# The expert loop of a hybrid encoder: the steps of two engines and the loading queue put in another order

## The diff under test

The same instructions are issued; only their order and the order of the waits changes, on ACT, DVE and SP. The order of PE and POOL is the same. On ACT and DVE the split of u for part n+2 is put ahead of the gelu and the gate multiply of part n, and the split of the next part's v ahead of the split of w. SP waits for its buffers one by one in the order in which DVE's new program frees them, so that u of part n+4 is loaded between v of part n+2 and v of part n+3. The diff, cut; `v_hi`, `gelu`, `w_hi`, `v_lo`, `gated` and `w_lo` are new names for the steps that stood in the loops, with the same waits:

```diff
@@ SP
-            def ahead(g, e, last):
...
-                sp.wait_ge(ulo, n + 1)
-                load_u(0 if last and e >= GROUP - 2 else n + 2, e % 2)
-                if not (last and e >= GROUP - 2):
-                    sp.wait_ge(vlo, n + 1)
-                    load_v(n + 2, e % 2)
-                    sp.wait_ge(wo, n + 3)
-                    load_g(n + 2, e % 2)
...
+            def ahead(g, last, stores):
+                n = g * GROUP
+                v_after(n + 0, 0)
+                for e in range(GROUP):
+                    if e == GROUP - 1 and not last:
+                        g_after(n + e, e % 2)
+                    if not last or e < 2:
+                        u_after(n + e + 2, e % 2, last)
+                    if e < GROUP - 1 and (not last or e < 2):
+                        g_after(n + e, e % 2)
+                    if e + 1 < GROUP and (not last or e + 1 < 2):
+                        v_after(n + e + 1, (e + 1) % 2)
+                    if stores:
+                        store_gates(n + e + 1)
+
+            u_after(0, 0)
+            u_after(1, 1)
...
@@ ACT
             with act.Fori(0, NG) as g:
...
+                act.wait_ge(om, g * NO + 1)
+                v_hi(g, 0)
+                for e in range(GROUP - 1):
+                    act.wait_ge(am, n + e + 2)
+                    u_hi(n + e + 2, e % 2)
+                    gelu(n + e, e)
+                    v_hi(g, e + 1)
+                    w_hi(n + e, e)
+                gelu(n + GROUP - 1, GROUP - 1)
+                u_hi(n + GROUP + 1, 1)
+                w_hi(n + GROUP - 1, GROUP - 1)
...
@@ DVE
             with dve.Fori(0, NG) as g:
+                n = g * GROUP
+                v_lo(n, 0)
+                for e in range(GROUP - 1):
+                    u_lo(n + e + 2, e % 2)
+                    gated(g, n + e, e)
+                    v_lo(n + e + 1, e + 1)
+                    w_lo(n + e, e)
+                gated(g, n + GROUP - 1, GROUP - 1)
+                u_lo(n + GROUP + 1, 1)
+                w_lo(n + GROUP - 1, GROUP - 1)
                 for e in range(GROUP):
...
+                    row_product(g, e)
```

More of the change, by code:

```diff
@@ L1882, in _, with u_after, v_after, g_after @@
                 load_g(n, n)
-            def ahead(g, e, last):
-                n = g * GROUP + e
+            def u_after(n, slot, dummy=False):
                 sp.wait_ge(ulo, n + 1)
-                load_u(0 if last and e >= GROUP - 2 else n + 2, e % 2)
-                if not (last and e >= GROUP - 2):
-                    sp.wait_ge(vlo, n + 1)
-                    load_v(n + 2, e % 2)
-                    sp.wait_ge(wo, n + 3)
-                    load_g(n + 2, e % 2)
-            for n in range(FIRST):
-                if n == GROUP:
+                load_u(0 if dummy else n + 2, slot)
+            def v_after(n, slot):
+                sp.wait_ge(vlo, n + 1)
+                load_v(n + 2, slot)
+            def g_after(n, slot):
+                sp.wait_ge(wo, n + 3)
+                load_g(n + 2, slot)
+            def ahead(g, last, stores):
[14 more added lines that the diff above has]
+            u_after(1, 1)
+            for g in range(FIRST // GROUP):
+                if g == 1:
                     sp.wait_ge(g_out, 32)
-                ahead(n // GROUP, n % GROUP, False)
-                store_gates(n + 1)
+                ahead(g, False, True)
             sp.wait_ge(g_out, 16 * (FIRST + 1))
             with sp.Fori(FIRST // GROUP, NG - 1) as g:
[L1902 to L1905, removed]
+                ahead(g, False, False)
+            ahead(NG - 1, True, False)
             for i in range(2):
@@ L1964, in _, with v_hi, gelu, w_hi @@
             u_hi(1, 1)
-            with act.Fori(0, NG) as g:
[L1966 to L1983, removed]
+            def v_hi(g, e):
+                act.wait_ge(v_in[e % 2], g * 32 + (e // 2) * 16 + 16)
+                act.copy(vh[:, e], vr[:, e % 2]).then_inc(vho, 1)
+            def gelu(n, e):
+                act.wait_ge(am, n + 2)
+                act.wait_ge(wlo, n + 1)
+                act.activation(w[:, e % 2], PS[:, 2 + e % 2, 0:DTOK], ACT.Gelu_apprx_tanh).then_inc(ge, 1)
+            def w_hi(n, e):
+                act.wait_ge(wo, n + 3)
+                act.copy(wh[:, e], w[:, e % 2]).then_inc(who, 1)
+            with act.Fori(0, NG) as g:
+                n = g * GROUP
[10 more added lines that the diff above has]
+                w_hi(n + GROUP - 1, GROUP - 1)
+                act.wait_ge(rd, n + GROUP)
                 act.activation(rg[:], ra[:], ACT.Gelu_apprx_tanh).then_inc(rge, 1)
@@ L2017, in _, with v_lo, gated, w_lo @@
             u_lo(1, 1)
-            with dve.Fori(0, NG) as g:
-                for e in range(GROUP):
[L2020 to L2034, removed]
+            def v_lo(n, e):
+                dve.wait_ge(vho, n + 1)
+                dve.tensor_tensor(vl[:, e], vr[:, e % 2], vh[:, e].bitcast(F32), ALU.subtract).then_inc(vlo, 1)
+            def gated(g, n, e):
+                dve.wait_ge(ge, n + 3)
+                dve.wait_ge(g_in[e % 2], g * 32 + (e // 2) * 16 + 16)
+                dve.tensor_tensor(w[:, e % 2], w[:, e % 2], gt[:, e % 2], ALU.mult).then_inc(wo, 1)
+            def w_lo(n, e):
+                dve.wait_ge(who, n + 1)
+                dve.tensor_tensor(wl[:, e], w[:, e % 2], wh[:, e].bitcast(F32), ALU.subtract).then_inc(wlo, 1)
+            with dve.Fori(0, NG) as g:
+                n = g * GROUP
+                v_lo(n, 0)
[7 more added lines that the diff above has]
+                w_lo(n + GROUP - 1, GROUP - 1)
+                for e in range(GROUP):
+                    row_product(g, e)
                 dve.wait_ge(rge, g + 1)
```

## The program it belongs to

```
u = peer_u[eb]                                   # the chosen experts' rows, 1024 wide
a = gelu(einsum('thkd,td->thk', u, xb))
wgt = a * gb                                     # gb: the gates of the chosen experts
out = einsum('thk,thkd->td', wgt, peer_v[eb])    # added to x
```

## The kernel as it stood

| | |
|---|---|
| median of 3 runs | 5006.38 us (5004.93 to 5008.29) |
| the profiled execution, its own time | 5007.78 us |
| span of the profiled execution, first to last instruction | 5006.0 us |
| busy share of the span: PE, DVE, ACT, POOL | 84%, 63%, 35%, 28% |
| granted clock of the matrix engine, mean over the span | 0.921 of full speed |
| expert stage, first layer: first u matmul to the end of the last v matmul | 1289.35 to 2494.76 us |
| expert stage, second layer | 3781.10 to 4986.90 us |

### One profiled run, no edit

How to read it: one execution, slowest core, us unless ns; L and a number is a source line. 1 busy time by engine, 2 the same in 40 slices (tenths; PEclk the granted TensorE clock), 3 DMA queues, 4 the chain that set the end, 5 groups by cost and what they waited for, 6 DMA issues and landing times. The chain is left out here.

```text
span 5006.0 us, 64200 instructions
## 1 busy us (share of the span) xinstructions
PE 4198.0 (84%) x21706; PEld 3734.1 (75%) x21706; DVE 3155.8 (63%) x5125; ACT 1736.2 (35%) x2506; POOL 1391.9 (28%) x992
## 2 busy tenths in 40 slices
PE   8869798646799999999897797886467999999997
PEld 6669677546688888888776796775466888888887
DVE  3464334599677777777735543336896777777776
ACT  2242222109543343333322322221094334334333
POOL 0143101155322322322201531112553232232231
PEclk9989899879899999999998898998798999999999
DMA  3100212105877777777531003120058777777775
GB/s 116 47 9 1 101 59 72 34 1 131 249 261 244 242 251 242 251 246 243 198 104 42 9 1 110 64 67 26 1 140 270 247 245 251 244 247 249 239 249 196
DMA packets 458568, 750.34 MB, mean 150 GB/s; under 512 B 241232, under 2 KB 278864, under 8 KB 458192
## 3 DMA queue, kind: packets, MB, share of 16 engines
q1 hardware_dynamic: 384720, 480.40, 29.5%
q0 software_dynamic: 73728, 268.47, 15.8%
HBM read 696.35 MB, written 52.43 MB: 150 GB/s over the span
## 5 line engine op out<-in xcount | busy, mean ns | idle before, releaser
L123 PE MATMUL banks<-act_hi,exp_uT_hi 128*128 128x384 f32 x2048 | 742.8, 363 | 183.6 <-DVE exp_uT_lo L1994 183.6
L1913 POOL DMA_INDIRECT exp_u_gathered<-in_peer_u,row_experts x256 | 390.3, 1525 | 1601.3 <-DVE exp_row_a L1999 1532.3
L124 PE MATMUL banks<-act_hi,exp_uT_lo 128*128 128x384 f32 x2048 | 732.7, 358 | 0.0
L125 PE MATMUL banks<-act_lo,exp_uT_hi 128*128 128x384 f32 x2048 | 732.4, 358 | 0.0
L124 PE MATMUL banks<-exp_v_hi,exp_w_lo 128*128 128x512 f32 x1536 | 598.4, 390 | 0.0
L123 PE MATMUL banks<-exp_v_hi,exp_w_hi 128*128 128x512 f32 x1536 | 598.1, 389 | 0.0
L125 PE MATMUL banks<-exp_v_lo,exp_w_hi 128*128 128x512 f32 x1536 | 597.7, 389 | 0.0
L123 PEld LDWEIGHTS banks<-act_hi,exp_uT_hi 128*128 128x128 f32 x2048 | 416.2, 203 | 208.1 <-DVE exp_uT_lo L1994 205.6
L124 PEld LDWEIGHTS banks<-act_hi,exp_uT_lo 128*128 128x128 f32 x2048 | 416.4, 203 | 2.4
L125 PEld LDWEIGHTS banks<-act_lo,exp_uT_hi 128*128 128x128 f32 x2048 | 415.2, 203 | 0.0
L1972 ACT CAST exp_v_hi<-exp_v_raw 128x1024 fp32r<-128x1024 f32 x256 | 268.0, 1047 | 355.1 <-PE banks L125 354.7
(11 more groups left out here) (386 smaller groups left out, 8295.8 us busy)
## 6 DMA issues: line engine op xcount, KB each, us to landing
exp_uT_raw<-in_peer_uT SPq DMA_DIRECT2D x260, 512.0 KB, 4.2
exp_v_raw<-in_peer_v SPq DMA_DIRECT2D x256, 512.0 KB, 4.3
exp_gates<-dense_gates SPq DMA_DIRECT2D x256, 192.0 KB, 2.7
win_project_raw<-in_w_in SPq DMA_DIRECT2D x32, 1024.0 KB, 5.5
dense_gates<-gate_block SPq DMA_DIRECT2D x6, 4096.0 KB, 20.7
wkv_project_raw<-in_w_xkv SPq DMA_DIRECT2D x16, 1024.0 KB, 5.0
wpq_project_raw<-in_peer_wq SPq DMA_DIRECT2D x16, 1024.0 KB, 5.1
dense_gates<-last_gates SPq DMA_DIRECT2D x4, 4096.0 KB, 20.7
```

The costliest lines, as they stand in the source:

```text
L123: pe.matmul(out, lhs[0], rhs[0], start=first, stop=False)
L124: pe.matmul(out, lhs[1], rhs[0], start=False, stop=False)
L125: return pe.matmul(out, lhs[0], rhs[1], start=False, stop=last)
L1913: pool.indirect_dma_start(out, None, table, bass.IndirectOffsetOnAxis(SL.row_idx[:, slot:slot + 1], 0)).then_inc(done, 16)
```

## Measured

New time over old: 0.951, so faster.

The changed kernel takes 4760.01 us (median of 4 runs, 4757.88 to 4763.35), the kernel before 5005.66 beside it (4 runs, 5003.36 to 5008.29): a ratio of 0.951, with a 95% interval of 0.9493 to 0.9526. The forecast was 4758. The profiled execution took 4763.35 us, with a span of 4761.5.

The account below looks back on a forecast made before the run. Bound: the matrix engine, losing time to u2's wait for DVE's low piece and a slower clock. Groups of 33.30 us and the ends save 124.0 and 124.3 a layer, 248.3 off 5007.8; median 1.4 lower: 4758 us, range 4744 to 4800.

Parts of the forecast that it names:

- The laying out of one group: New group's steps and deadlines on all engines, from old durations: no wait of the matrix engine, 33.30 us a group.
- u2's later dependence: Of u2's low piece and the bank emptied by u0's gelu, the later is now the gelu, done at 7.24.
- u2's room: Third u part of a group on the matrix engine, due 8.48: the gelu it needs is done 1.2 us early.
- some 3: DVE's work in a group: fits in 33.30 us with some 3 us left at its tightest place.
- The clock: Matrix engine's slower clock after u2's wait in groups 1 to 31: 46 us of a layer's gain, waits being 76.
- the floor: A group whose matrix engine never waits takes 33.30 us; this excludes a gain above 4.07 us.
- a late landing: SP's load for the next u0, landing after 5.9 us: delays only that u0, due 20 us later.
- The first group: Group 0 of each layer: u2's cast no longer stands behind the gate multiply; 1.2 us taken, between none and 2.76.
- u2's two dependences: u2 needs its low piece, ready at 6.86, and its bank emptied by u0's gelu, done at 7.24; due 8.48.
- Groups 1 to 31: 31 × 33.30 = 1032.3 us a layer against 1154.4 and 1154.7: gains of 122.1 and 122.4.
- the stage's end: After the last group of a stage: gains the 0.7 us of DVE's tail.
- Rival 4: Some step stands behind the same event as before: groups stay at 37.24 us, kernel 5006 us; chance 0.02.

Follow-up runs that it names:

- experiments 6 and 7: Kernel after, with one and two more casts on ACT ahead of the first gelu in each group: 4769.39 us (ratio 0.952) and 4825.09 us (0.9635).
- experiment 3: Kernel before, with 14 matmuls whose result is not used put ahead of u2 in each group: 4934.27 us, ratio 0.9852.
- Experiment 1: The change's new order of splits on ACT and DVE alone, SP's loads ordered as in the kernel before: 5332.22 us, ratio 1.0638 to the kernel before.
- Experiment 2: The change's new order of SP's loads alone, ACT and DVE as in the kernel before: 5005.5 us, ratio 0.9993 to the kernel before.

## Afterwards

### Why the prediction was right, and which of its terms were off

**The group, step by step.** Timelines of ACT and of DVE after, in the same group as above, which answer to the earlier trace rows:

```profile
1704.41 1.28 ACT L1983 ACT_TABLE_LOAD   x1 [8.45 <-PE banks L125]
1705.71 1.05 ACT L1983 CAST exp_v_hi<-exp_v_raw 128x1024 fp32r<-128x1024 f32 x1
1708.66 1.05 ACT L1977 CAST exp_uT_hi<-exp_uT_raw 128x1024 fp32r<-128x1024 f32 x1 [1.91 <-PE banks L125]
1709.73 1.28 ACT L1988 ACT_TABLE_LOAD   x1
1711.03 0.49 ACT L1988 ACTIVATE exp_w<-banks 128x384 f32<-128x384 f32 x1
...
1717.14 1.05 ACT L1977 CAST exp_uT_hi<-exp_uT_raw 128x1024 fp32r<-128x1024 f32 x1 [0.81 <-PE banks L125]
```

```profile
1709.75 1.23 DVE L2018 TENSOR_TENSOR exp_uT_lo<-exp_uT_raw,exp_uT_hi 128x1024 fp32r<-128x1024 f32 x1 [1.73 <-ACT exp_uT_hi L1977]
...
1714.10 1.22 DVE L2018 TENSOR_TENSOR exp_uT_lo<-exp_uT_raw,exp_uT_hi 128x1024 fp32r<-128x1024 f32 x1
...
1724.38 1.22 DVE L2023 CUSTOM_DVE_ANT_0 exp_u_gathered<-exp_u_gathered,rows 128x1024 f32<-128x1024 f32 x1
...
1736.59 1.88 DVE L2038 TENSOR_TENSOR residual<-banks,residual 128x512 f32<-128x512 f32 x3
1740.11 1.23 DVE L2044 TENSOR_TENSOR exp_v_lo<-exp_v_raw,exp_v_hi 128x1024 fp32r<-128x1024 f32 x1 [1.64 <-ACT exp_v_hi L1983]
```

Less the group's start of 1704.15, against the predicted t:

| step | predicted | measured |
|---|---|---|
| u2's low piece starts | 5.58 | 5.60 |
| first gelu starts, ends | 6.75, 7.24 | 6.88, 7.37 |
| u3's low piece starts | 9.98 | 9.95 |
| cast of the next u0 | 12.98 | 12.99 |
| first row product | 20.4 | 20.23 |
| end of the last additions | 34.6 | 34.32 |
| group | 33.30 | 33.32 |

The laying out of one group from the durations of before held within 0.3 us at each of these steps, and u2's later dependence is the gelu, as forecast.

**u2's room** was put at 1.2 us and is 0.96 (experiments 6 and 7). The gelu ends 0.13 later than laid out, and u2's first matmul follows a late gelu by 0.14 (with two casts the gelu ran from 1726.75 for 0.49, and u2 came at 1727.38): 8.48 − 7.37 − 0.14 = 0.97. I had left this last step out.

**A step that I did not see: the table load at the group's head.** Before, it stood between ACT's wait for v's load and its wait for the matrix engine, and ran while the v part was still at work. Timeline of ACT before, ahead of the group of the earlier trace rows:

```profile
1743.06 1.28 ACT L1972 ACT_TABLE_LOAD   x1 [0.25 <-issue]
1750.28 1.05 ACT L1972 CAST exp_v_hi<-exp_v_raw 128x1024 fp32r<-128x1024 f32 x1 [5.94 <-PE banks L125]
```

The new program puts the wait for the matrix engine first, and the table load stands behind it, at 1704.41, 0.26 into the group. v's cast starts at t = 1.56 where it was at 0.20, and the group's first v load goes out at 4.12 (1708.27) instead of staying at 3.27. This comes out of DVE's room: of the "some 3" us it stands 1.64 ahead of v's low piece (1740.11, in the next group), and 1.73 are left ahead of u2's. The groups do not feel it.

**The clock.** The median group with the wait filled takes 35.97 us, the mean group before 37.24: the fall cost 1.27 us a group on average (1.40 in the group of the earlier trace rows), against the 46 / 31 = 1.5 that I took; the wait and the slower matmuls right behind it cost the other 35.97 − 33.32 = 2.65, against 2.45. The split was a little off; the forecast needed only the sum of the two, the measured group less the floor. Rows 2 and 3 had the fall right behind the wait, and experiment 3 shows that one caused the other. The Trainium skill (TensorE: Matmul & The Clock Gate, HAM oscillation) puts such falls down to gaps longer than this one. By that, filling this one would have left the clock as it was; experiment 3 disagrees, with 1.00 instead of 0.96. Nor is the fall certain: 6 of the 62 groups before had the same wait and took 35.95 to 35.99 us, without it; why these six stays open.

**The loads.** Timeline of SP after, which answers to the earlier trace rows: the first v load, the load for the next u0, and the gates'.

```profile
1708.27 0.33 SPq L1859 DMA_DIRECT2D exp_v_raw<-in_peer_v  x1
1711.22 0.33 SPq L1856 DMA_DIRECT2D exp_uT_raw<-in_peer_uT  x1
1712.47 0.33 SPq L1862 DMA_DIRECT2D exp_gates<-dense_gates  x1
```

u's load goes out at t = 7.07 (7.0 was predicted) and is used 5.92 us later, against a median landing of 4.5 on the page (4.2 in the earlier trace rows). The DMA share is 0.83 where 0.82 was predicted. Experiment 1 shows what this half was for: without it the casts of u3 and of the next u0 and u1 each stand some 4 us, which the prediction did not say. It held that a late landing delays only the next group's u0; in experiment 1 the standing casts hold up ACT's later steps, and the v part of the same group waits 2.96 us.

**The first group: the term that failed.** I took 1.2 us a layer, and it is 0.2 and 0.3: 50.76 and 50.87 after (1337.63 − 1286.87 in the first layer) against 50.99 and 51.14 before (1340.34 − 1289.35). Timelines of SP, ACT and PE in that group, after:

```profile
1301.78 0.87 SPq L1856 DMA_DIRECT2D exp_uT_raw<-in_peer_uT  x2
```

```profile
1306.99 1.04 ACT L1977 CAST exp_uT_hi<-exp_uT_raw 128x1024 fp32r<-128x1024 f32 x1 [16.38 <-DMA exp_uT_raw<-in_peer_uT]
1308.05 1.28 ACT L1988 ACT_TABLE_LOAD   x1
1309.35 0.49 ACT L1988 ACTIVATE exp_w<-banks 128x384 f32<-128x384 f32 x1
```

```profile
1309.98 0.66 PE L123 MATMUL banks<-act_hi,exp_uT_hi 128*128 128x384 f32 x1 [12.01 <-ACT exp_w L1988]
```

Timeline of PE at u2 in the same group, before:

```profile
1313.03 0.69 PE L123 MATMUL banks<-act_hi,exp_uT_hi 128*128 128x384 f32 x1 [12.66 <-DVE exp_uT_lo L1994]
```

u2's cast did come earlier in the group, at t = 20.12 in place of 21.32 (1310.67 in the earlier trace rows, less 1289.35). But behind it now stand a table load and the gelu, 1308.05 to 1309.84, which before were done long ahead of it, since ACT did not yet wait for this u. So u2 starts 0.57 us earlier (23.11 against 23.68) and not 1.20; it then lasts 7.05 us in place of 6.72, at a granted clock of 0.57 against 0.60 over those stretches, and 0.2 is left. Experiment 2, with the loads' new order alone, shows what the loads by themselves give here: its first groups take 48.26 and 48.86 us, 2.7 and 2.3 less than before. What they give was taken back by the new order on ACT and DVE, as the prediction's own argument on u2's two dependences would have told, had I applied it to this group.

**The sum.** Groups 1 to 31 gave 1154.42 − 1033.07 = 121.4 and 1154.66 − 1033.08 = 121.6 (predicted 122.1 and 122.4), the first groups 0.2 and 0.3 (1.2 each), the stage's end 0.75 in the second layer (0.7): after the last v part the span goes on for 18.35 us (4761.5 − 4743.15), and before for 19.1. The work ahead of the first stage was 2.5 us shorter in this execution and that between the stages 2.1 longer, which nearly cancel. So 244.4 was measured between the profiled executions, and 248.3 predicted; of the 3.9 between them the first groups are 1.9, and the other groups 0.7 and 0.8.

**Rival 4** (it does not do what it says) falls with the timelines above.

### What to carry to other kernels

Where two engines pass pieces to each other, put first in both orders the piece that the busiest engine needs next, then let the loads follow the order in which the buffers now come free: either half alone was worth nothing or cost 6%. Lay the new group out from the durations of the old trace, step by step with its deadlines; this held within 0.3 us at the steps that I laid out, missed a table load of 1.28 us that moved with the order of two waits, and failed in the one group where I guessed instead. When a short wait comes with a slower clock, price both, and test it by giving the engine work during the wait whose result is not used.

### What the runs showed of the hardware that was not expected

- A matrix engine that stood still for 2.29 us lost its clock in 56 of 62 groups, at 1.4 us in each; one that stood still for 0.78 us in each group kept 1.00 from 1400 to 2300; one that filled the 2.45 us with 14 matmuls whose result is not used kept 1.00, for a kernel 74 us faster.
- The table load of 1.28 us at the group's head stood behind the first of two waits in both orders of them that were run: it ran beside the v part in the one, and put v's cast 1.36 us later in the other.
- This loop's loads and gathers ran at 339 GB/s and a DMA share of 0.94 over 900 us without a wait of the matrix engine; the median landing of u's 512 KB grew from 4.5 to 6.2 us, and ACT stood 25 us in all for loads.
- At the start of the stage a store of 256 KB took 18.6 us to land, and a load of 512 KB issued behind it was used 15.7 us after its issue, with the DMA engines busy at 1.00.
